# Prompt attention with values stationary and gates turned in place of outputs

### What is the reference?

```python
def blk(args):
    qi, bi = args
    s = jnp.einsum('bqhd,bkhd->bhqk', qi, k)
    s = jnp.where(kpos[None, :] <= qpos[:, None], s, -jnp.inf)
    p = jax.nn.softmax(s, axis=-1)
    return jnp.einsum('bhqk,bkhd->bqhd', p, v)
...
o_b = attend(q, k, v).reshape(B, T, MLA_VW) * jax.nn.silu(g_b)
y = jnp.concatenate([o_a, o_b], axis=-1) @ w_out
```

### Which lines change?

For each query tile, units are put into groups of at least two heads (27 groups). The values become the weights of the value matmuls, 64 columns wide, and the turned probabilities move; even heads write to output partitions 0 to 63, odd heads to 64 to 127, so the outputs come out turned already. The gates, not the outputs, are divided by the sums of the exponentials (`weigh`), turned by TensorE (`turn_gates`), and copied by ScalarE (`keep_gates`); a product of outputs and turned gates goes straight into `big` (`gate`). The turned probabilities get three buffers in place of two. The core of the diff:

```diff
-    last_of = {i: n for n, (i, h) in enumerate(units)}
+    groups, group_of = [], []
+    for n, (i, h) in enumerate(units):
+        if HEADS[i] > 1 or h % 2 == 0:
+            groups.append((i, h, max(HEADS[i], 2), []))
+        groups[-1][3].append(n)
+        group_of.append(len(groups) - 1)
+    ending = {g[3][-1]: at for at, g in enumerate(groups)}
     parts, order = [[] for _ in units], []
-    outs = {}
-    for n in range(N + 2):
-        if n < N:
-            for lo in range(0, len(blocks[n]), 4):
-                parts[n].append(len(order))
-                order.append((n, lo, min(lo + 4, len(blocks[n]))))
-        for i in range(PT):
-            if last_of[i] + 2 == n or (n == N + 1 and last_of[i] + 2 > n):
-                outs[i] = len(order)
-                order.append((i, None, None))
+    gate_at = []
+    for n in range(N):
+        for lo in range(0, len(blocks[n]), 4):
+            parts[n].append(len(order))
+            order.append((n, lo, min(lo + 4, len(blocks[n]))))
+        if n in ending:
+            gate_at.append(len(order))
+            order.append((n, None, None))
+    PB = 3
...
-        prT = c.sb(ctx, "prT", [P, 2, PT, P])
+        prT = c.sb(ctx, "prT", [P, PB, PT, P])
         mx = c.sb(ctx, "mx", [P, PT * HM])
         den = c.sb(ctx, "den", [P, PT * HM])
-        ob = c.sb(ctx, "ob", [P, 2, VW])
+        ob = c.sb(ctx, "gates_weighed", [P, 2, VW])
+        gT = c.sb(ctx, "gates_turned", [P, 2, HM // 2, P])
         s = [c.ps(ctx, f"att_s{i}", [P, 2 * 512]) for i in range(2)]
         pt = [c.ps(ctx, f"att_pt{i}", [P, 4, P]) for i in range(2)]
         po = [c.ps(ctx, f"att_po{i}", [P, 512]) for i in range(2)]
...
-                def value(n):
-                    i, h = units[n]
-                    if n >= 2:
-                        pe.wait_ge(weighed, n - 1)
-                    for at in parts[n]:
-                        pe.wait_ge(t_kept, p_before[at + 1])
-                        _, lo, hi = order[at]
-                        for b in range(lo, hi):
-                            e, j = blocks[n][b]
-                            mm = pe.matmul(po[n % 2][:, (e - h) * VD:(e - h + 1) * VD], prT[:, n % 2, b, :],
-                                           VB[:, j, e * VD:(e + 1) * VD], start=(j == 0), stop=(j == i))
+                def turn_gates(g):
+                    pe.wait_ge(weighed, g + 1)
+                    free(gate_at[g])
+                    for j in range(groups[g][2] // 2):
+                        mm = pe.transpose(pt[gate_at[g] % 2][:, j, :], ob[:, g % 2, j * P:(j + 1) * P], c.ident[:, :])
+                    mm.then_inc(g_turned, 1)
+
+                def value(g):
+                    i, h, heads, of = groups[g]
+                    if g >= 2:
+                        pe.wait_ge(gated, g - 1)
+                    pe.wait_ge(t_kept, p_before[parts[of[-1]][-1] + 1])
+                    for e in range(0, heads, 2):
+                        for j in range(i + 1):
+                            for k, w in enumerate(HALVES):
+                                n = of[k] if len(of) > 1 else of[0]
+                                b = j if len(of) > 1 else (e + k) * (i + 1) + j
+                                mm = pe.matmul(po[g % 2][w, e // 2 * P:(e // 2 + 1) * P],
+                                               VB[:, j, (h + e + k) * VD:(h + e + k + 1) * VD], prT[:, n % PB, b, :],
+                                               start=(j == 0), stop=(j == i))
                     mm.then_inc(valued, 1)
 
-                def turn_out(i):
-                    pe.wait_ge(weighed, last_of[i] + 1)
-                    free(outs[i])
-                    for j in range(4):
-                        mm = pe.transpose(pt[outs[i] % 2][:, j, :], ob[:, i % 2, j * P:(j + 1) * P], c.ident[:, :])
-                    mm.then_inc(o_turned, 1)
-
                 score(0)
-                for n in range(N + 2):
+                for n in range(N + 1):
                     if n + 1 < N:
                         score(n + 1)
                     if n < N:
                         turn(n)
-                    for i in reversed(range(PT)):
-                        if last_of[i] + 2 == n and n <= N:
-                            turn_out(i)
-                    if 1 <= n <= N:
-                        value(n - 1)
-                turn_out(0)
+                    if n in ending:
+                        turn_gates(ending[n])
+                    if n - 1 in ending:
+                        value(ending[n - 1])
 
...
-                def keep_out(i):
-                    act.wait_ge(o_turned, PT - i)
-                    act.activation(big[:, 4:8, cols(i)], pt[outs[i] % 2][:, :, :], ACT.Copy).then_inc(o_kept, 1)
+                def keep_gates(g):
+                    pairs = groups[g][2] // 2
+                    act.wait_ge(g_turned, g + 1)
+                    if g >= 2:
+                        act.wait_ge(gated, g - 1)
+                    act.activation(gT[:, g % 2, 0:pairs, :], pt[gate_at[g] % 2][:, 0:pairs, :], ACT.Copy).then_inc(g_kept, 1)
 
...
-                def weigh(n):
-                    i, h = units[n]
-                    dve.wait_ge(valued, n + 1)
-                    step(dve, dve.reciprocal(den[:, index(n)], den[:, index(n)]))
-                    if i < PT - 2 and h == 0:
-                        dve.wait_ge(o_turned, PT - i - 2)
-                    for e in range(HEADS[i]):
-                        at = slice((h + e) * VD, (h + e + 1) * VD)
-                        m = i * HM + h + e
-                        w = dve.scalar_tensor_tensor(out=ob[:, i % 2, at], in0=po[n % 2][:, e * VD:(e + 1) * VD],
-                                                     scalar=den[:, m:m + 1], in1=gb[:, i, at], op0=ALU.mult, op1=ALU.mult)
-                    w.then_inc(weighed, 1)
+                def weigh(g):
+                    i, h, heads, of = groups[g]
+                    dve.wait_ge(exped, of[-1] + 1)
+                    d4 = den[:, i * HM + h:i * HM + h + heads]
+                    step(dve, dve.reciprocal(d4, d4))
+                    if g >= 2:
+                        dve.wait_ge(g_turned, g - 1)
+                    dve.tensor_tensor(ob[:, g % 2, 0:heads * VD].rearrange("p (e w) -> p e w", w=VD),
+                                      gb[:, i, h * VD:(h + heads) * VD].rearrange("p (e w) -> p e w", w=VD),
+                                      over(d4, 2, VD), ALU.mult).then_inc(weighed, 1)
+
+                def gate(g):
+                    i, h, heads, of = groups[g]
+                    pairs = heads // 2
+                    dve.wait_ge(valued, g + 1)
+                    dve.wait_ge(g_kept, g + 1)
+                    dve.tensor_tensor(big[:, 4 + h // 2:4 + h // 2 + pairs, cols(i)],
+                                      po[g % 2][:, 0:pairs * P].rearrange("p (e q) -> p e q", q=P),
+                                      gT[:, g % 2, 0:pairs, :], ALU.mult).then_inc(gated, 1)
 
                 biggest(0)
                 for n in range(N + 1):
                     if n + 1 < N:
                         biggest(n + 1)
+                    if n in ending:
+                        weigh(ending[n])
                     if n < N:
-                        if n >= 2:
-                            dve.wait_ge(valued, n - 1)
+                        if n >= PB:
+                            dve.wait_ge(valued, group_of[n - PB] + 1)
                         for at in parts[n]:
                             _, lo, hi = order[at]
                             dve.wait_ge(turned, p_before[at + 1])
-                            dve.tensor_copy(prT[:, n % 2, lo:hi, :], pt[at % 2][:, 0:hi - lo, :]).then_inc(t_kept, 1)
-                    if n >= 1:
-                        weigh(n - 1)
+                            dve.tensor_copy(prT[:, n % PB, lo:hi, :], pt[at % 2][:, 0:hi - lo, :]).then_inc(t_kept, 1)
+                    if n - 1 in ending:
+                        gate(ending[n - 1])
```

More of the change, by code:

```diff
@@ L1088, in prompt_attention @@
         scored, maxed, exped = c.sem("scored"), c.sem("maxed"), c.sem("exped")
-        turned, t_kept, valued, weighed = c.sem("p_turned"), c.sem("p_kept"), c.sem("valued"), c.sem("weighed")
-        o_turned, o_kept = c.sem("ob_turned"), c.sem("ob_kept")
+        turned, t_kept, valued, gated = c.sem("p_turned"), c.sem("p_kept"), c.sem("valued"), c.sem("gated")
+        weighed, g_turned, g_kept = c.sem("gates_weighed"), c.sem("gates_turned"), c.sem("gates_kept")
         q_in = c.shared("pq_in")
@@ L1127, in free @@
                         if order[at - 2][1] is None:
-                            pe.wait_ge(o_kept, o_before[at - 1])
+                            pe.wait_ge(g_kept, o_before[at - 1])
                         else:
@@ L1189, in _ @@
                     ex.then_inc(exped, 1)
[L1190 to L1195, removed]
+                    if n - 1 in ending:
+                        keep_gates(ending[n - 1])
+                keep_gates(ending[N - 1])
```

### What did one profiled run look like?

How to read it: one execution, slowest core, us unless ns; L and a number is a source line. 1 busy time by engine, 2 the same in 40 slices (tenths; PEclk the granted TensorE clock), 3 DMA queues, 4 the chain that set the end, 5 groups by cost and what they waited for, 6 DMA issues and landing times. The chain is left out here.

```text
span 2011.2 us, 30614 instructions
## 1 busy us (share of the span) xinstructions
PE 1787.9 (89%) x10530; PEld 1507.0 (75%) x10530; DVE 1055.6 (52%) x1978; ACT 736.7 (37%) x1580; POOL 355.0 (18%) x534
## 2 busy tenths in 40 slices
PE   3999999667969987999999999997698899999799
PEld 2986887444547774998888888886487888888587
DVE  4133000575656774575775765766522656557611
ACT  6233111223522231454544544543322454554200
POOL 1000000322300001332232232230110222133300
PEclk9999999888979995999999999999799899999899
DMA  4201221402010002321232232230421011012221
GB/s 129 74 21 58 68 74 59 137 18 64 10 67 1 1 1 68 81 63 48 55 87 54 52 87 54 54 85 3 151 85 55 26 47 47 23 47 78 86 94 52
DMA packets 133515, 118.93 MB, mean 59 GB/s; under 512 B 48241, under 2 KB 114754, under 8 KB 133250
## 3 DMA queue, kind: packets, MB, share of 16 engines
q1 hardware_dynamic: 128018, 109.61, 19.2%
q10 hardware_dynamic: 5360, 7.59, 1.1%
HBM read 98.23 MB, written 18.91 MB: 58 GB/s over the span
## 5 line engine op out<-in xcount | busy, mean ns | idle before, releaser
L1548 PE MATMUL pg_k<-keys_queries,latents_high 128*128 128x288 f32 x2048 | 375.8, 305 | 0.0
L1548 PEld LDWEIGHTS pg_k<-keys_queries,latents_high 128*128 128x128 f32 x2048 | 296.0, 189 | 0.4 <-issue 0.4
L1665 DVE TENSOR_REDUCE ss<-sq_p 128x8 f32<-128x512 f32 x256 | 174.7, 682 | 145.5 <-ACT sq_p L1615 145.0
L2119 PE MATMUL rg_z<-x_odd_high,rg_w_parts 128*128 128x364 f32 (+1 forms) x960 | 242.3, 332 | 8.5 <-DVE x_odd_low L210 8.5
L1615 ACT ACTIVATE sq_p<-pg_k 128x512 f32<-128x512 f32 x256 | 153.0, 598 | 230.7 <-PE pg_k L1548 222.2
L1548 PE MATMUL pg_k<-keys_queries,latents_low 128*128 128x288 f32 x1024 | 219.9, 296 | 0.0
L2119 PEld LDWEIGHTS rg_z<-x_odd_high,rg_w_parts 128*128 128x128 f32 x960 | 172.0, 190 | 10.7 <-issue 10.1
L1548 PEld LDWEIGHTS pg_k<-keys_queries,latents_low 128*128 128x128 f32 x1024 | 163.7, 188 | 0.0
L2119 PE MATMUL rg_z<-x_odd_low,rg_w_parts 128*128 128x364 f32 (+1 forms) x480 | 158.5, 330 | 0.0
L456 PE MATMUL pz<-w_even_high,x_even_high 128*128 128x512 f32 (+5 forms) x360 | 135.2, 375 | 12.5 <-DVE w_even_low L210 6.4
L1660 DVE TENSOR_TENSOR latents_low<-pg_c,latents_high 128x256 fp32r<-128x256 f32 x256 | 107.7, 421 | 49.4 <-ACT latents_high L1608 45.5
(11 more groups left out here) (375 smaller groups left out, 3300.2 us busy)
## 6 DMA issues: line engine op xcount, KB each, us to landing
cp<-in_cache_ckv SPq DMA_DIRECT2D x256, 128.0 KB, 2.0
w_even<-in_w_in_even SPq DMA_DIRECT2D x32, 256.0 KB, 2.6
wu<-in_w_in_odd SPq DMA_DIRECT2D x10, 512.0 KB, 3.9
wg<-in_w_in_odd SPq DMA_DIRECT2D x10, 512.0 KB, 5.1
norm_xs<-in_x_p SPq DMA_DIRECT2D x8, 512.0 KB, 3.6
kr<-in_cache_kr SPq DMA_DIRECT2D x256, 16.0 KB, 1.8
out_w<-in_w_out_even SPq DMA_DIRECT2D x8, 512.0 KB, 4.6
out_res<-in_x_p SPq DMA_DIRECT2D x8, 512.0 KB, 4.4
```

What stands on the lines that cost most here:

```text
L1548: mm = pe.matmul(pk[p % 2][:, a, 0:WIDE + HQ // 2], w[:, p % CS, k, :], WQ[:, b % 2, k, s, a, :], start=(m == 0 and k == 0), stop=(m == 2 ...
L1665: dve.tensor_reduce(ss[:, p // NPG % 2, p % NPG, :], sq[:, p % 2, :, :], X, ALU.add).then_inc(summed, 1)
L2119: mm = pe.matmul(pz[z][:, j, 0:m], w[:, k, :], x[:, k, t0:t0 + m], start=(k == 0 and part == 0), stop=(k == KC - 1 and part == 2))
```

### How fast was the old version?

| what | value |
|---|---|
| median of three runs | 2017.79 us (2012.87 to 2017.88) |
| span of the profiled execution | 2011.2 us |
| TensorE matmul busy | 1787.9 us, 89% |
| TensorE weight loads busy | 1507.0 us, 75% |
| VectorE busy | 1055.6 us, 52% |
| ScalarE busy | 736.7 us, 37% |
| the attention stage, first scores to last copy | about 574 to 771 us |
| granted clock, 650 to 700 us and 760 to 772 us | 1.00 and 0.50 |

### Did it help?

Run time went up by 1.9%.

| | median us | range | ratio to the kernel before (95% interval) |
|---|---|---|---|
| before | 2017.84 | 2012.87 to 2018.83 | |
| changed | 2050.45 | 2048.18 to 2054.12 | 1.0186 (1.0157 to 1.0215) |

The account below looks back on a forecast made before the run. TensorE was taken to set the pace in the steady part of the attention stage. Values -31 us, waits +44 us and the end -3 us summed to +10 us, so 2028 us, range 2010 to 2048.

Parts of the forecast that it names:

- Values at half the price: Attention stage: 576 value passes of 108 ns, 62 us of TensorE, are halved because pairs overlap: -31 us.
- Waits: At TensorE's turns of gates, 27 waits of 2.1 us for the vector engine's copy replace eight of 1.6 us: +44 us.
- The end of the stage: At the attention stage's end, eight last products and the copy after their turn shrink to one product: -3 us.
- The clock: More idle time on TensorE may also lower its clock, which adds to the forecast time; no size given.
- The strongest way to the other side: Waits mostly fall where TensorE would wait anyway, so about half of 44 us is lost: 2006 us; chance of faster 0.24.

### Why the direction was right and the size was not

The main cause of the loss: the gates are turned once for each group, 27 times where the outputs were turned eight times, at a place in TensorE's order where each turn waits for the vector engine's copy of probabilities with nothing queued ahead; that idle time, 53.9 us where it had been 14.1 us, cost itself and also brought TensorE's clock down. Putting the turn of the gates one step later in TensorE's order, and changing nothing else, took the kernel from 2050.45 to 1987.88 us, 1.5% below the kernel before.

The forecast was slower by 10 us, and 33 us were measured. The 10 us were -31 us from the values, +44 us from waits, -3 us at the end. Point by point:

- Values at half the price: held for the passes, less so for the time. A pass takes 54 ns where it took 108 ns. Three quarters of that come from alternating the two halves of the output partitions: with the halves one after the other a pass took 95 ns. The Trainium skill, page "TensorE: Matmul & The Clock Gate", section "The mechanism", has matmuls on separate tiles of the array run at the same time; the 54 ns against 95 ns agree. The 41 ns a pass that alternating gives are 24 us over 576 passes. In a version of the changed kernel whose gates are turned into unused columns of the outputs' PSUM bank, and so wait for no copy, they were worth 15 to 17 us: it took 1980.16 us alternating and 1994.80 us with the halves one after the other, 0.9% more by the ratios.
- Waits: held in mechanism and nearly in size. Forecast were 27 waits of 2.1 us, 57 us, for eight of 1.6 us, 13 us; measured were 53.9 us in 27 turns for 14.1 us in eight, so +40 us in place of +44 us.
- The end of the stage: held. The last work after the values is one product of 0.69 us in place of 3.4 us of products, a turn and a copy.
- The clock: this is the step that failed. The prediction said that more idle time "may also lower TensorE's clock, which adds above" and put no price on it. The granted clock of the changed kernel is 0.86, 0.86 and 0.90 from 600 to 750 us where it was 0.93, 1.00 and 0.97. With the waits filled by matmuls whose results nobody uses, it is 1.00 there, and the kernel takes 2022.32 us, 28 us less, though it does more work. That is 0.4% above the kernel before, some 8 us, where the priced terms alone had +10 us.
- How the 33 us divide is an estimate. Mean granted clocks of 0.90 over 197 us of the stage before and 0.83 over 236 us after are about 39 and 80 us at the lower level, and 41 us more at half the speed cost about 20 us. The stage got 39 us longer; with +40 us of waits, 20 us of clock and -3 us at the end, about 18 us are left for what the values gave, where -31 us were forecast. So the unpriced clock is about 20 us, and the term of the values, taken over in full from the passes to the time, was too large. No run measures the two apart.
- The strongest way to the other side, that the waits would fall into time in which TensorE waits for the vector engine anyway, was wrong. With the turn moved, the wait fell from 53.9 to 11.4 us and the stage got shorter by 62.7 us, more than the wait.

A sign of the clock's part lay in the kernel before, though not its size. Of its six turns that wait for the copy, three lie between 640 and 720 us, where the clock was 1.00, and three in stretches with a clock of 0.91 (600 to 640 us) and 0.88 (720 to 760 us): the same wait goes with a lowered clock at one place and not at another. With six of its eight turns moved one step later it held 1.00 from 600 to 720 us and took 1998.95 us, where the kernel before took 2010.74 us beside it. And with its outputs turned 27 times in place of eight, and everything else as before, it took 2092.50 us: waits up by 25 us, the clock of three stretches down to 0.71 to 0.84. The same page of the Trainium skill, section "A second HAM failure mode: psum-queue depth-cycling", tells of a kernel in which short idle times between groups of matmuls, repeated often, make the clock swing between its two levels; the rows here agree.

What the change is worth by itself: with the turns moved one step later in the changed kernel and in the kernel before, it gains 0.8% (ratio 0.9852 beside 0.9934). With the gates in the unused columns of the output bank as well, 1980.16 us, it is 1.7% faster than the kernel before. Not settled is why the clock of the kernel with 27 turns of outputs fell lower than that of the changed kernel, whose waits are longer.

### What carries over to other kernels?

Count how often an engine's program reaches a wait with no independent work queued ahead of it, and put such work there: swapping two calls was worth 62.6 us here. A wait on TensorE is to be priced twice, by its length and by the clock it may cost; compare the granted clock of stretches with and without such waits, and where in doubt fill the wait with matmuls whose results nobody uses and see whether the time falls. Small matmuls that write to the two halves of the partitions belong in alternating order: 54 ns a pass against 95 ns here.

### What did the runs show of the hardware?

Added work made a kernel faster: 416 passes that nobody needs, put into TensorE's waits, took 28 us off, the mean granted clock of the stage going from 0.83 to 0.98. Value passes with weights of 64 columns and 128 moving columns took 54 ns each when the two halves of the output partitions alternated and 95 ns when they did not. Waits that grew by 25 us in the kernel with 27 turns of outputs went with a stage that grew by 85 us; the clock, at 0.71 to 0.84 from 600 to 720 us where it was 0.91 to 1.00, lengthens the matmuls in between. Sixteen value passes took 1.09 us at the higher level and 1.98 us at the lower.
